# Attention layer on eight cores: first token tiles and weight chunks in halves, squares on two engines, masks and part of the output from ScalarE's queue

## The edit

Token tiles 0 and 1 and weight chunks 0 and 1 are loaded in two column halves each. For these tiles ScalarE squares the first half and VectorE the second; they are normed, turned and cut by halves. The chunks are cut by halves, with new words HA and LA for the first half. ORDER is rearranged up to the first key unit, and LOADS too. The masks of the second and third group of heads are fetched from ScalarE's queue and no longer from GpSimd's. ScalarE scales 384 output columns instead of 512 and issues the store of them itself.

```diff
+HALVED = 2
+FINE = 2
+OUT_ACT = 384
...
-F F F NM0 F F F F GB Wl SQ0 F Wh F GC XT0 F F NM1 SQ1 F Wl F VN7:0 F Wh XT1 VN7:1 SQ2 NM2 NM3 SQ3 E VN3:0 XT2 E VN3:1 SQ4 NM4
-    XT3 Wh E Wl VN4:0 NM5 SQ5 Wl Wh GW VN4:1 XT4 SQ6 E VN5:0 VN5:1 SQ7 NM6 NM7 XT5 Wl Wh Q0:0 Wl Wh VN6:0 E VN6:1 XT6 XT7 Wl Wh
-    Wl Wh Q0:1 E Kslc.0:0 E Kslc.0:1 QE0 Kslc.1:0 E Wh QT0 Kslc.1:1 Wl VT:0 VT:1
+SQ0 F F F F F F NM0 F HA F LA GB Wh XT0 GC SQ1 Wl F NM1 F VN7:0 Wh LA Wl HA XT1 F NM2 SQ2 E VN7:1 NM3 SQ3 VN3:0 XT2 NM4 SQ4 VN3:1
+    XT3 Wh VN4:0 E GW Wh Wl E NM5 VN4:1 SQ5 XT4 Wl VN5:0 E VN5:1 NM6 SQ6 XT5 Q0:0 NM7 SQ7 Wl VN6:0 Wh VN6:1 Wl Wh XT6 E XT7 Wl
+    Wh Wl Wh Q0:1 E Kslc.0:0 E Kslc.0:1 QE0 Kslc.1:0 E Wh QT0 Kslc.1:1 Wl VT:0 VT:1
...
-LOADS = "x0 w0 x1 w1 x2 x3 w2 x4 x5 w3 x6 x7 w4".split()
+LOADS = "x0 w0 x1 w1 x2 x3 w2 x4 w3 x5 x6 w4 x7".split()
...
+                    if c < FINE:
+                        sp.dma_start(raw[c][:, 0:HALF], w_chunks[c][:, 0:HALF]).then_inc(s_raw_first[c], 16)
+                        sp.dma_start(raw[c][:, HALF:D], w_chunks[c][:, HALF:D]).then_inc(s_raw[RAW[c]], 16)
+                        return
...
+                    if n < HALVED:
+                        sp.dma_start(xt[n][:, 0:HALF], x_v[TILE_ORDER[n]][:, 0:HALF]).then_inc(s_x[n], 16)
+                        sp.dma_start(xt[n][:, HALF:D], x_v[TILE_ORDER[n]][:, HALF:D]).then_inc(s_x_second[n], 16)
+                        continue
...
-                for h in (1, 0):
-                    sp.wait_ge((s_fin_act, s_fin)[h], 1)
-                    sp.dma_start(out[:, h * HALF:(h + 1) * HALF], out_row[:, h * HALF:(h + 1) * HALF]).then_inc(s_out, 16)
+                sp.wait_ge(s_fin, 1)
+                sp.dma_start(out[:, OUT_ACT:D], out_row[:, OUT_ACT:D]).then_inc(s_out, 16)
...
-                pool.dma_start(table[:, 0:WCOLS + CP], tab_wc_in).then_inc(s_tab, 16)
...
-                pool.dma_start(table[:, :], tab_dil_in).then_inc(s_tab, 16)
...
                         for k in range(part * KT // 2, (part + 1) * KT // 2):
+                            if c < FINE and k == part * KT // 2 + KT // 4:
+                                pe.wait_ge(*low_cut(c))
...
-                            nc.scalar.activation(out_row[:, 0:HALF], out_row[:, 0:HALF], ACT.Copy, scale=fstat[:, 4:5]).then_inc(s_fin_act, 1)
+                            nc.scalar.activation(out_row[:, 0:OUT_ACT], out_row[:, 0:OUT_ACT], ACT.Copy, scale=fstat[:, 4:5]).then_inc(s_fin_act, 1)
+                            act.wait_ge(s_fin_act, 1)
+                            act.dma_start(out[:, 0:OUT_ACT], out_row[:, 0:OUT_ACT]).then_inc(s_out, 16)
...
+                    if n < HALVED:
+                        nc.scalar.activation(ps[:, 6, :], xt[n][:, 0:HALF], ACT.Square, accum_out=stat[:, 0, n:n + 1]).then_inc(s_sq, 1)
+                        act.wait_ge(s_sq, n + 1)
+                        act.wait_ge(s_sq_bias, n + 1)
+                        nc.scalar.activation(stat[:, 1, n:n + 1], stat[:, 0, n:n + 1], ACT.Sqrt, scale=1.0 / D, bias=stat[:, 4, n:n + 1]).then_inc(s_rt, 1)
+                        return
...
+                    elif step[0] == "HA":
+                        c = step[1]
+                        act.wait_ge(s_raw_first[c], 16)
+                        nc.scalar.activation(wh[c][:, 0:HALF], raw[c][:, 0:HALF], ACT.Copy).then_inc(s_wh_first, 1)
...
+                        if i == NH - 1:
+                            act.wait_ge(s_max, STAT0[NH])
+                            act.dma_start(table[:, 0:WCOLS + CP], tab_wc_in).then_inc(s_mask, 16)
+                        if i == FIRST_DIL - 1:
+                            act.wait_ge(s_max, STAT0[FIRST_DIL])
+                            act.dma_start(table[:, :], tab_dil_in).then_inc(s_mask, 16)
...
-                    if step[0] == "Wl":
+                    if step[0] == "SQ" and step[1] < HALVED:
+                        n = step[1]
+                        dve.wait_ge(s_x_second[n], 16)
+                        nc.vector.tensor_tensor_reduce(ps[:, 7, :], xt[n][:, HALF:D], xt[n][:, HALF:D], 1.0, 0.0, ALU.mult, ALU.add,
+                                                       accum_out=stat[:, 3, n:n + 1]).then_inc(s_sq_second, 1)
+                        dve.wait_ge(s_sq_second, n + 1)
+                        nc.vector.tensor_scalar(stat[:, 4, n:n + 1], stat[:, 3, n:n + 1], 1.0 / D, EPS, ALU.mult, ALU.add).then_inc(s_sq_bias, 1)
+                    elif step[0] == "Wl":
+                        cut_low(step[1])
+                    elif step[0] == "LA":
+                        c = step[1]
+                        dve.wait_ge(s_wh_first, c + 1)
+                        nc.vector.tensor_tensor(wl[c][:, 0:HALF], raw[c][:, 0:HALF], wh[c][:, 0:HALF].bitcast(f32), ALU.subtract).then_inc(s_wl_first, 1)
```

More of the change, by code:

```diff
@@ L271, in read_schedule @@
             steps.append((word,))
+        elif word in ("HA", "LA"):
+            steps.append((word, sum(step[0] == word for step in steps)))
         else:
@@ L366, in program @@
         gates = sbuf("gates", [P, NGATE])
-        stat, eps = sbuf("stat", [P, 3, NT]), sbuf("eps", [P, 1])
+        stat, eps = sbuf("stat", [P, 5, NT]), sbuf("eps", [P, 1])
         smax, negm, lsum, rsum = (sbuf(n, [P, NSTAT]) for n in ("smax", "negm", "lsum", "rsum"))
@@ L371, in program @@
         s_zero, s_zero_dve = sem("s_zero"), sem("s_zero_dve")
-        s_row = sem("s_row")
+        s_x_second = [sem(f"s_x_second{i}") for i in range(HALVED)]
+        s_sq_second, s_sq_bias = sem("s_sq_second"), sem("s_sq_bias")
+        s_raw_first = [sem(f"s_raw_first{c}") for c in range(FINE)]
+        s_wh_first, s_wl_first = sem("s_wh_first"), sem("s_wl_first")
+        s_row, s_mask = sem("s_row"), sem("s_mask")
         s_g, s_ones, s_spread, s_table, s_const, s_ident, s_gpos, s_tab, s_aug, s_w1, s_w2 = (
@@ L546, in _ @@
                 nc.gpsimd.memset(prob[:, WCOLS + CP:WCOLS + P], 0.0).then_inc(s_pad, 1)
-                pool.wait_ge(s_max, STAT0[NH])
-                pool.dma_start(table[:, 0:WCOLS + CP], tab_wc_in).then_inc(s_tab, 16)
                 pool.wait_ge(s_s, FIRST_DIL)
                 pool.dma_start(qb[DH:AUG, :, :], slope_in[1]).then_inc(s_slope, 16)
-                pool.wait_ge(s_max, STAT0[FIRST_DIL])
-                pool.dma_start(table[:, :], tab_dil_in).then_inc(s_tab, 16)
                 pool.wait_ge(s_s, NITEM - 2)
@@ L569, in turn_tile @@
                         pe.wait_ge(s_ident, 2)
-                        pe.wait_ge(s_xn_half, 1)
+                    if n < HALVED:
+                        pe.wait_ge(s_xn_half, n + 1)
                     else:
@@ L578, in turn_tile @@
                     for k in range(KT):
-                        if n == 0 and k == KT // 2:
+                        if n < HALVED and k == KT // 2:
                             last.then_inc(s_turn_half, 1)
-                            pe.wait_ge(s_xn, 1)
+                            pe.wait_ge(s_xn, n + 1)
                         last = nc.tensor.transpose(ps[:, 2 + 2 * (n % 2) + k // 4, (k % 4) * P:(k % 4 + 1) * P],
@@ L637, in dense @@
                         t = u[1]
-                        if t == OWN and part == 0:
-                            pe.wait_ge(s_xl_half, 1)
+                        if TILE_ORDER.index(t) < HALVED and part == 0:
+                            pe.wait_ge(s_xl_half, TILE_ORDER.index(t) + 1)
                         else:
@@ L643, in dense @@
                         high, low = high_low(c)
-                        pe.wait_ge(*low_cut(c))
+                        if c < FINE:
+                            pe.wait_ge(s_wl_first, c + 1)
+                        else:
+                            pe.wait_ge(*low_cut(c))
                         rows = slice(t * P, (t + 1) * P)
                         for k in range(part * KT // 2, (part + 1) * KT // 2):
+                            if c < FINE and k == part * KT // 2 + KT // 4:
+                                pe.wait_ge(*low_cut(c))
                             cols = slice(k % 4 * 2 * P, (k % 4 + 1) * 2 * P)
@@ L833, in cut_high @@
                     act.wait_ge(s_raw[RAW[c]], 16 * RAW[:c + 1].count(RAW[c]))
+                    if c < FINE:
+                        nc.scalar.activation(wh[c][:, HALF:D], raw[c][:, HALF:D], ACT.Copy).then_inc(s_wh, 1)
+                        return
                     if SLOT_BEFORE[c] is not None:
@@ L932, in _ @@
                         t, bank = TILE_ORDER[n], 2 + 2 * (n % 2)
[L933 to L937, removed]
+                        if n < HALVED:
+                            act.wait_ge(s_turn_half, n + 1)
+                            nc.scalar.activation(xh[:, 0:4, t * P:(t + 1) * P], ps[:, bank, :].rearrange("p (k t) -> p k t", t=P), ACT.Copy).then_inc(s_xh_half, 1)
+                            act.wait_ge(s_turn, n + 1)
+                            nc.scalar.activation(xh[:, 4:8, t * P:(t + 1) * P], ps[:, bank + 1, :].rearrange("p (k t) -> p k t", t=P), ACT.Copy).then_inc(s_xh, 1)
```

(19 more changed lines are left out.)

## The program it belongs to

```python
def hybrid_layer(xn, w_in, ...):
    proj = jnp.einsum('bsd,dc->bsc', xn, w_in)      # q, k, v, gates of both branches
    ...
    o_nsa = nsa_attention(...)     # three softmaxes: compressed, selected, window; 8 heads
    o_nsa = o_nsa.reshape(B, S, NSA_WIDTH) * jax.nn.silu(z_n)
    o_dil = dilated_attention(...) # 8 heads, three dilation patterns
    o_dil = o_dil.reshape(B, S, DIL_WIDTH) * jax.nn.silu(z_d)
    mg = jax.nn.sigmoid(mg.reshape(B, S, 2, D_MODEL))
    merged = (mg[:, :, 0] * jnp.einsum('bsc,cd->bsd', o_nsa, w_br_nsa)
              + mg[:, :, 1] * jnp.einsum('bsc,cd->bsd', o_dil, w_br_dil))
    return jnp.einsum('bsd,de->bse', merged, w_out)

h = x
xn = rmsnorm(h, norm_g)            # x * rsqrt(mean(x*x) + 1e-6) * g
h = h + hybrid_layer(xn, ...)
return rmsnorm(h, final_g)
```

## The kernel as it stood

| | |
|---|---|
| time, median of 3 runs | 322.92 us (322.42 to 323.65) |
| profiled execution, its own time | 320.53 us |
| its span (slowest core) | 318.7 us |
| TensorE matmul busy | 304.0 us (95%) |
| VectorE busy | 234.1 us (73%) |
| ScalarE busy | 208.1 us (65%) |
| DMA | 41.24 MB, mean 129 GB/s |
| chain that ended last | PE 75%, DVE 13%, ACT 7%, DMA 2% |

### Its profile

One profiled execution on the slowest core, in us unless ns is written; L12 is line 12 of the kernel. 1 busy time (PEld: TensorE's weight loads), 2 busy tenths in 40 slices (PEclk: granted clock), 3 DMA queues, 4 the chain that ended last, 5 costly groups with the idle time before them and its releaser, 6 DMA issues.

```text
span 318.7 us, 4881 instructions; the slowest of 8 cores (316.6 to 318.7 us)
## 1 busy us (share of the span) xinstructions
PE 304.0 (95%) x1825; PEld 267.6 (84%) x1825; DVE 234.1 (73%) x443; ACT 208.1 (65%) x353; POOL 11.8 (4%) x28
## 2 busy tenths in 40 slices
PE   8689999999999999999999999999999999998992
PEld 6689988889988888888999999889999888777681
DVE  3679944658978867989687858667654557898993
ACT  3689838554554655866864666798745568898833
POOL 1020500000000010000000100000001000000000
PEclk9799999999999999999999999999999999999997
DMA  7859794200301241233513471603460905989911
GB/s 180 292 148 285 181 254 137 68 0 0 121 20 61 70 130 47 74 125 100 156 56 87 120 194 26 193 0 84 124 186 11 229 31 135 298 259 302 287 39 66
DMA packets 16232, 41.24 MB, mean 129 GB/s; under 512 B 1601, under 2 KB 7777, under 8 KB 16082
## 3 DMA queue, kind: packets, MB, share of 16 engines
q1 hardware_dynamic: 14976, 37.23, 40.1%
q0 software_dynamic: 1232, 3.72, 4.6%
q10 hardware_dynamic: 2, 0.00, 0.0%
HBM read 40.42 MB, written 0.52 MB: 128 GB/s over the span
## 4 chain that ended last, share of the span: by engine, by line
PE 75%; DVE 13%; ACT 7%; DMA 2%; issue 2%; SPq 0%; ACTq 0%; DVEq 0%
PE ps L562 19%; PE ps L564 18%; PE ps L563 18%; PE ps L741 5%; PE ps L772 5%; DVE wl L1017 3%; PE ps L728 3%; PE ps L729 3%; DMA raw<-in_w_chunks 2%; DVE xl L1017 2%; PE ps L582 2%; DVE pt L1230 2%; ACT ka L868 1%; ACT wh L837 1%; DVE prob L1224 1%
## 5 line engine op out<-in xcount | busy, mean ns | idle before, releaser
L562 PE MATMUL ps<-wh,xh 128*128 128x256 f32 (+1 forms) x224 | 71.2, 318 | 3.8 <-DVE xl L1168 2.7
L563 PE MATMUL ps<-wl,xh 128*128 128x256 f32 (+1 forms) x224 | 70.0, 312 | 0.0
L564 PE MATMUL ps<-wh,xl 128*128 128x256 f32 (+1 forms) x224 | 69.9, 312 | 0.0
L1017 DVE TENSOR_TENSOR wl<-raw,wh 128x1024 fp32r<-128x1024 f32 x48 | 58.2, 1218 | 10.8 <-ACT wh L837 10.6
L837 ACT ACTIVATE wh<-raw 128x1024 fp32r<-128x1024 f32 x48 | 49.9, 1053 | 19.0 <-PE ps L564 11.8
L562 PE MATMUL ps<-xh,wh 128*128 128x512 f32 (+2 forms) x136 | 52.4, 385 | 0.2 <-DVE wl L1017 0.2
L564 PE MATMUL ps<-xh,wl 128*128 128x512 f32 (+2 forms) x136 | 51.4, 378 | 0.0
L563 PE MATMUL ps<-xl,wh 128*128 128x512 f32 (+2 forms) x136 | 51.3, 377 | 0.0
L562 PEld LDWEIGHTS ps<-wh,xh 128*128 128x128 f32 x224 | 43.2, 193 | 6.4 <-DVE xl L1168 2.9
L564 PEld LDWEIGHTS ps<-wh,xl 128*128 128x128 f32 x224 | 43.2, 193 | 2.3
L563 PEld LDWEIGHTS ps<-wl,xh 128*128 128x128 f32 x224 | 43.2, 193 | 2.0
(11 more groups left out here) (213 smaller groups left out, 464.1 us busy)
## 6 DMA issues: line engine op xcount, KB each, us to landing
raw<-in_w_chunks SPq DMA_DIRECT2D x50, 512.0 KB, 4.8
xt<-in_x SPq DMA_DIRECT2D x8, 512.0 KB, 6.6
over_h<-in_w_chunks SPq DMA_DIRECT2D x6, 512.0 KB, 7.2
over_l<-in_w_chunks SPq DMA_DIRECT2D x6, 512.0 KB, 7.6
w<-in_w POOLq DMA_DIRECT2D x1, 1024.0 KB, 10.4
table<-in_tab_slc POOLq DMA_DIRECT2D x1, 512.0 KB, 5.3
table<-in_tab_dil POOLq DMA_DIRECT2D x1, 512.0 KB, 5.8
x_own<-in_x POOLq DMA_DIRECT2D x1, 512.0 KB, 4.7
```

Source lines behind the costliest of these rows:

```text
L562: nc.tensor.matmul(dst, lh, rh, start=first, stop=False, skip_group_check=True)
L563: nc.tensor.matmul(dst, lh, rl, start=False, stop=False, skip_group_check=True)
L564: return nc.tensor.matmul(dst, ll, rh, start=False, stop=last, skip_group_check=True)
L1017: nc.vector.tensor_tensor(low, given, high.bitcast(f32), ALU.subtract).then_inc(s_wl, 1)
```

## Expected

TensorE, busy 304.0 of 318.7 us, was taken to bound the kernel nearly everywhere, so only head and tail could be won: 322.92 - 1.4 - 0.3 = 321.2 us, range 319.6 to 322.8.

## On the chip

About level: a run takes 0.40% more time than it did.

The changed kernel took 323.45 us in the median of 20 runs, the kernel before 322.12 us beside it (20 runs): ratio 1.0040, 95% interval 1.0029 to 1.0052. It is 0.4% slower, not 0.5% faster. Runs in which one die ran over 1% longer than the other at a lower clock (one of the 20 here, at 331.02 us; three of ten with more fillers; one of ten with whole loads, at 356.05 us) are left out of the ratios, and for the changed kernel's repeat, with three such runs of five, only medians are given.

The account below looks back on a forecast made before the run.

Parts of the forecast that it names:

- a head 1.4 us shorter: First 20 us: TensorE about 1.6 us earlier from tile 2 on, of which 1.4 us is kept after VectorE's added work.
- a tail 0.3 us shorter: Last 4 us: ScalarE scales 384 columns in about 0.56 instead of 0.72 us, store issued beside the other; 0.3 us less.
- the half clock: TensorE at 0.50 from 12 to 14 us: probably stays, as TensorE still idles some 2.5 us before the first product.
- 1.45 us off what follows: Before the first product: gain copy behind the tile and shorter chunk cut save 1.0 plus about 0.45 us; product near 10.2.
- the rival story: VectorE, full from 30 to 40 us, gets 1.5 us more, halved loads land later: last tile 2 us late, 324.9 us; slower 0.06.
- Tile 1 in halves: Head, after the first quarter unit: tile 1 in halves should take TensorE's later 0.95 us wait away.
- VectorE's full stretch from 30 to 40 us: VectorE busy 9.93 of 10 us; its added 1.5 us should be paid by 1.8 us idle between 14 and 20.
- The masks: Masks moved to ScalarE's queue: they feed no TensorE wait that the trace shows, so 0 us.

Follow-up runs that it names:

- the last two experiments: Changed kernel with ten more fillers: with loads whole again, 319.54 us, ratio 0.9961; with squares of tiles 0 and 1 back on ScalarE, 321.15 us, ratio 1.0013.

## Review

### Why the prediction was wrong

The prediction was 321.2 us (319.6 to 322.8), from a head 1.4 us shorter and a tail 0.3 us shorter. The time was 323.45 us, 1.3 us above the kernel before instead of 1.7 below it. Of these 3.0 us the late chunk makes some 1.0, the half clock some 0.9 and the missing gain of the tail 0.3, by estimates from the runs told below; the rest is open.

**The main cause: the transfers in halves put off the chunk whose early cut the change is about.** The prediction took the landing of chunk 0 from the old trace (8.42 on its core) and took 1.45 us off what follows. That part came true: from the start of the last cut of chunk 0 to the first product it took 3.36 us before and 2.00 after, as means of the eight cores. But the sum put the cost of four issues where two stood at nothing. Only the rival story named loads that land later, as one of two reasons for a last tile 2 us late, and a slower kernel had a chance of 0.06. The bytes of chunk 0 were issued at 1.72 and 2.81 us instead of 1.26, and the last cut of the chunk began at a mean of 8.84 us where the whole cut used to begin at 7.83. This ate 1.0 us, and the first product came 0.35 us sooner (10.84, before 11.19) instead of 1.45.

With the transfers of the first two tiles and chunks made whole again and ten more fillers on TensorE, the last cut was at 8.01 and the first key product at 41.12 (9.01 and 42.15 with halved transfers and the same fillers), and the kernel took 319.54 us against 320.42 us of the kernel before: ratio 0.9961. The halved transfers with the same fillers gave 1.0019. The difference of 0.6% or 1.9 us is read across two chips, so the 1.0 us at these points of the traces is the firmer figure: all four traces with halved transfers have the last cut at 8.84 to 9.18 us, all four with whole ones at 7.56 to 8.01. On one chip, the kernel with whole loads took 319.54 us and one with halved loads, the same fillers and the squares on ScalarE 321.15 us. Whether the later issue or the smaller transfers themselves delay the last bytes was not taken apart.

**The half clock was taken to stay as it was, and it grew.** The step was that the half clock "probably stays, as TensorE still idles for some 2.5 us before the first product". It was read on the only core that had it: that core idled 2.72 us there, the other seven 0.7 to 1.5 us, at full clock. In the changed kernel TensorE idled in two pieces, on the slowest core 1.71 us before the first product and 1.07 us inside its unit, and then five of eight cores, in a repeat seven of eight, stood at 0.50 for 3.4 or 6.8 us. So the third tile's turn, which was to come 1.6 us sooner, came 0.35 us later (19.33, before 18.98), and the first key product 0.6 us later (42.94, before 42.36). From the first product to the first key product cores of the kernel before took 31.1 us at full clock; cores 0 and 3 of the changed kernel, with 6.8 us at half clock, took 32.7 and 32.6. The slowest of eight cores sets the time, so a loss that befalls most of them is nearly always in it. In the trace with ten more fillers no core was at half clock before 20 us, and the median was 0.9 us lower (325.96 to 325.10 us), though the runs overlap. The Trainium skill (TensorE: Matmul & The Clock Gate, What's actually happening) says that the throttled clock is the default state and that activity releases it; what the added fillers did here agrees. They were no sure cure: with the same fillers and the squares on ScalarE, two of eight cores fell to 0.50 for 3.4 us. Fewer fillers in the old head brought no more half clock (one core of eight, ratio 0.9993), so it was not the number of fillers alone.

**Tile 1 in halves took its wait away, but little came of it.** The wait for the low part of tile 1, 0.57 us on most cores of the kernel before and 0.95 on the one that the prediction read, is gone from all cores. In its place TensorE waits 0.43 us at the third turn, where it is at full clock, for VectorE to norm tile 2. From the second turn to the third it took 5.09 us before and 4.96 with fillers. In front of it, VectorE got 0.84 us of squares and sums between tile 0 and the rest of chunk 0, which is part of the new stop. From the first product to the second turn it is 2.70 us before and 2.67 with fillers, clock at 1.00 in both but on one core. Giving the squares back to ScalarE moved the wait: VectorE then stood idle 0.88 us for the root (ratio 1.0013). So sharing the squares was neutral as far as these runs tell.

**VectorE's full stretch from 30 to 40 us was not the limit**, as the prediction hoped and its strongest rival doubted. From the third turn to the first key product it took 23.38 us before, 23.37 with fillers and 23.20 with whole loads, so what the head gains arrives. One core of the changed kernel, the one with the earliest first product, waited 0.98 us for VectorE on the way, at 29 us.

**The tail was right in mechanism, and the term was near:** with only the new masks and the new tail put into the kernel before, it took 0.25 us less from the last residual sum to the end of the span (5.77 instead of 6.02) where 0.3 was foretold, and 5.82 in the changed kernel. Yet this kernel took 324.49 us against 324.45. The time less the longest span was 1.88 us there and 1.69 before, so the gain is gone outside the spans; why was not tried. The masks were right: no wait for them.

The stretches at 0.81 don't follow the head. On one chip, four kernels took as a mean of their cores 278.2 to 278.4 us from the first key product to the end of the span, two with the old head and two with the new, with 0.81 in all of them. The changed kernel and the kernel before had nearly the same mean clock there (0.974 and 0.975), and the difference was 1.5 us all the same. What stays open is why the two dies lay further apart with the changed kernel (0.966 and 0.982 against 0.972 and 0.977): its mean core was no longer than before (321.3 against 321.2 us), its slowest 1.0 us longer.

### What to carry to other kernels

When a transfer is halved so that its first half can be used sooner, count the issues that now stand before the last byte of whatever is needed next: four issues put the second half's issue 1.55 us later here, and took back 1.0 of the 1.36 us that the finer cuts and the moved copy gave. Look at the granted clock of every core, not of one: when waits are moved at the head, fill the old gap and the new stop, since a dip that befalls most cores is in nearly every time, and look again afterwards: the same fillers kept the clock in two traces and not in a third. The finer cuts and the new order, with ten more fillers and without the halved loads, are worth keeping (ratio 0.9961); without the fillers this was not tried.

### What the runs showed that was not expected

The half clock at the head is a matter of chance for a single core, while some of the eight had it in both traces of the changed kernel: with the same program 5 and 7 cores fell, some for 3.4 us and some for 6.8. The 0.81 clock came in the same few stretches (beginning near 35, 50, 155, 240, 255 and 290 us) to kernels with the old head and the new on one chip, by whole dies or pairs of cores, while on the chip of the last two experiments neither trace showed any; the kernel before took 324.45 us on the one and 320.42 us on the other. That is 1.3%, three times what the whole change made, and only runs on one chip can be set side by side.
